# A DeltaNet trunk kernel: one weight panel's low part at each change of groups made by GpSimd instead of VectorE

### What is the reference?

```python
def gated_deltanet(h, w_in, conv_w, a_log, dt_bias, norm_g, w_o):
    proj = h @ w_in
    qkv, z, b, a = jnp.split(proj, [...], axis=-1)
    qkv = jax.nn.silu(causal_depthwise_conv(qkv, conv_w)).astype(jnp.float32)
    ...
    o = chunk_gated_delta_rule(q, k, v, beta, g)
    o = o * lax.rsqrt(jnp.mean(o * o, axis=-1, keepdims=True) + RMS_EPS) * norm_g.astype(jnp.float32)
    o = o * jax.nn.silu(z.astype(jnp.float32).reshape(bsz, seq, B_V_HEADS, B_HEAD_DIM))
    return o.reshape(bsz, seq, B_V_DIM).astype(h.dtype) @ w_o
```

### What was edited?

At the three changes of groups the low part of that one panel is made by GpSimd, behind the power of the second block's norm, with the same subtraction. VectorE skips it there, and waits for GpSimd's count before the panel that follows.

```diff
+        pool_low = [LIST[g] + AHEAD_LO[g][9] - 1 for g in range(GROUPS - 1)]
...
                 for b in range(TB):
                     rsqrt(r8[:, 4 * b:4 * b + 4], ss8[:, 4 * b:4 * b + 4], 4, "sq_ready", 2 * g + 1 + b, 1.0 / BH)
+                if g + 1 < GROUPS:
+                    n = pool_low[g]
+                    pool.wait_ge(hi_ready, n + 1)
+                    pool.wait_ge(lo_ready, n)
+                    pool.tensor_tensor(slot(wlo, n, SPLIT), slot(raw, n, RAW), slot(whi, n, SPLIT).bitcast(F32),
+                                       ALU.subtract).then_inc(lo_ready, 1)
...
                 dve.wait_ge(hi_ready, v + 1)
+                if v - 1 in pool_low:
+                    dve.wait_ge(lo_ready, v)
                 dve.tensor_tensor(slot(wlo, n, SPLIT), slot(raw, n, RAW), slot(whi, n, SPLIT).bitcast(F32),
                                   ALU.subtract).then_inc(lo_ready, 1)
...
                         if g + 1 < GROUPS:
                             projected_v(g + 1)
-                        ahead(9)
+                            lo_panels.n += 1
+                        else:
+                            ahead(9)
                         if g + 1 < GROUPS:
                             conv_taps(g + 1, 0, (2,))
```

### What does the profiler show before the change?

The page is one execution under the profiler, slowest core; times in us unless marked ns, Lnnn a source line. Parts: engine busy times, 40 slices in busy tenths (PEclk is TensorE's granted clock), DMA queues, the critical chain, the costliest instruction groups (busy, mean ns, idle before and its releaser), DMA issues.

```text
span 1522.6 us, 34574 instructions
## 1 busy us (share of the span) xinstructions
PE 1491.7 (98%) x15454; PEld 878.5 (58%) x15454; DVE 543.9 (36%) x773; ACT 370.3 (24%) x594; POOL 158.2 (10%) x167
## 2 busy tenths in 40 slices
PE   8999999999999998999999999999999999999997
PEld 6778888877777777634344345344344344444444
DVE  5755455576958675512022021021011201210221
ACT  5554443474646454200000000000000000000000
POOL 0100000123424232001000000010010010010000
PEclk9999999999999999999999999999999999999999
DMA  9337555543242305699999999999999999999991
GB/s 347 110 99 266 193 171 189 189 143 113 82 144 79 111 28 185 232 373 416 420 417 420 410 418 420 402 419 421 408 420 419 402 419 420 408 421 415 411 421 52
DMA packets 113097, 450.37 MB, mean 296 GB/s; under 512 B 11136, under 2 KB 42400, under 8 KB 82240
## 3 DMA queue, kind: packets, MB, share of 16 engines
q1 hardware_dynamic: 109424, 437.10, 73.2%
q0 software_dynamic: 3536, 11.14, 1.9%
HBM read 440.87 MB, written 7.34 MB: 294 GB/s over the span
## 4 chain that ended last, share of the span: by engine, by line
PE 92%; DVE 4%; ACT 2%; issue 1%; DMA 1%; SPq 0%; POOL 0%; POOLq 0%; DVEq 0%; ACTq 0%
PE banks L2097 38%; PE banks L2112 19%; PE banks L1561 8%; PE banks L1563 8%; PE banks L1562 8%; PE banks L2001 1%; PE banks L1977 1%; PE banks L1629 1%; DMA raw<-in_attn_w_qkv_dram 1%; DVE cvall L1234 1%; DVE wlo L1033 1%; PE banks L2049 1%; PE banks L1990 1%; PE banks L2011 1%; PE banks L1684 1%
## 5 line engine op out<-in xcount | busy, mean ns | idle before, releaser
L2097 PE MATMUL banks<-ring,xg 128*32 128x512 f32 (+1 forms) x6144 | 581.1, 539 | 0.0
L2097 PEld LDWEIGHTS banks<-ring,xg 128*32 128x32 f32 x6144 | 198.8, 110 | 369.8 <-issue 367.1
L2112 PE MATMUL banks<-ring,ehT 128*32 128x256 f32 x5376 | 293.0, 379 | 0.0
L1384 DVE TENSOR_TENSOR ehid<-banks,esil 64x1536 f32<-64x1536 f32 (+1 forms) x32 | 81.0, 2530 | 564.9 <-ACT esil L958 564.4
L2112 PEld LDWEIGHTS banks<-ring,ehT 128*32 128x32 f32 x5376 | 174.6, 110 | 120.0 <-issue 7.4
L958 ACT ACTIVATE esil<-banks 64x1536 f32<-64x1536 f32 (+1 forms) x32 | 39.4, 1277 | 698.1 <-PE banks L2097 698.1
L1033 DVE TENSOR_TENSOR wlo<-raw,whi 128x2048 fp32r<-128x2048 f32 x74 | 173.0, 2338 | 78.5 <-ACT whi L708 78.4
L1561 PE MATMUL banks<-whi,xhi 128*128 128x512 f32 x448 | 182.9, 408 | 3.1 <-DVE xlo L1125 1.9
L1563 PE MATMUL banks<-whi,xlo 128*128 128x512 f32 x448 | 175.3, 391 | 0.0
L1562 PE MATMUL banks<-wlo,xhi 128*128 128x512 f32 x448 | 174.9, 390 | 0.0
L708 ACT CAST whi<-raw 128x2048 fp32r<-128x2048 f32 x74 | 141.2, 1907 | 48.9 <-PE banks L1563 44.5
(11 more groups left out here) (328 smaller groups left out, 1179.3 us busy)
## 6 DMA issues: line engine op xcount, KB each, us to landing
ring<-in_moe_w_down_dram SPq DMA_DIRECT2D x112, 1024.0 KB, 10.9
ring<-in_moe_w_up_dram SPq DMA_DIRECT2D x64, 1024.0 KB, 12.1
ring<-in_moe_w_gate_dram SPq DMA_DIRECT2D x64, 1024.0 KB, 11.1
ring<-in_moe_w_gate_dram SPq DMA_DIRECT2D x64, 768.0 KB, 8.5
ring<-in_moe_w_up_dram SPq DMA_DIRECT2D x64, 768.0 KB, 9.9
raw<-in_dn_w_in_dram SPq DMA_DIRECT2D x16, 1024.0 KB, 5.1
raw<-in_ffn_w_gate_dram SPq DMA_DIRECT2D x22, 512.0 KB, 4.0
raw<-in_ffn_w_up_dram SPq DMA_DIRECT2D x22, 512.0 KB, 4.9
```

What stands on the lines that cost most here:

```text
L1384: i = dve.tensor_tensor(ehid[64 * s:64 * s + 64, 0:TILES * n_].rearrange("p (t k j) -> p t k j", t=TILES, k=k_), by_row(products, s), by_r ...
L2097: p_ = pe.matmul(bank[3 * s + t][TILE * q:TILE * (q + 1), 0:n_], xg[:, t, k, :], w[q // 2][:, s, q % 2, :], start=k == 0, stop=k == KT - 1)
L2112: i = pe.matmul(token_tile(6, t, q, 256), ehT[c][:, h_:h_ + TILE], w[:, at_:at_ + 256], start=c == 0 and m == 0 and k == 0 and t % 2 == 0, ...
```

### What were the times without the change?

| | |
|---|---|
| time, median of 3 runs | 1522.36 us (1522.28 to 1526.58) |
| the profiled execution's own time | 1524.39 us |
| its span | 1522.6 us |
| PE busy | 1491.7 us (98%) |
| DVE busy | 543.9 us (36%) |
| ACT busy | 370.3 us (24%) |
| POOL busy | 158.2 us (10%) |
| low parts of panels on DVE | 74, 173.0 us in all |
| chain that ended last | PE 92%, DVE 4%, ACT 2% |

### Did it help?

The kernel needs nearly the same time, 0.27% more.

The kernel with the change takes 1527.6 us (median of seven runs, 1525.62 to 1530.12) against 1523.87 us before (seven runs, 1522.28 to 1526.58): ratio 1.0027, 95% interval 1.0017 to 1.0036. It is slower by about 4 us (0.0027 x 1523.87 us = 4.1 us; the medians differ by 3.7 us). The span of the profiled execution went from 1522.6 to 1526.0 us.

A forecast was written before the change was run, and what follows sets the result against it. TensorE was taken to bound the kernel, VectorE little behind. Slip of 2.2 us less 1.01 us slack, about 1.2 to 1.8 us late, makes 3.6 to 5.4 us over three changes: 1526.5 us, between 1521.8 and 1530.0.

The forecast's parts named there:

- That the engines exclude each other when both read from SBUF: At each change of groups, GpSimd's subtraction shuts out VectorE's gate product until 392.5 or later; it ends near 393.2, not 391.1.
- That the 2.29 us removed were worth little: VectorE's subtraction of 2.29 us, removed three times, was mostly spent waiting for ScalarE's copies out of PSUM; gain 0.4 us at most.
- The length of the subtraction: GpSimd's subtraction of 2048 columns takes about 4.1 us, by 2.04 us for twice 512 columns, until 392.5 or later.
- The step from VectorE to TensorE: Taps slip about 2.2 us; 1.01 us of slack before E takes part; qk and TensorE come 1.2 to 1.8 us late.
- That the panel itself is in time and its late raw slot costs nothing: The low part GpSimd makes at each change of groups is ready in time, and its raw slot, freed late, costs nothing.
- That nothing gives the delay back: TensorE, busy with filling work, has no idle time later to give back the 3.6 to 5.4 us of three changes.
- The way to the other side: Gate product not shut out, as short instructions slip between; time stays at 1522.1 us. Chance within 0.3%: 0.52.

### Why the forecast of a small loss held, and where its sum was off

**The main cause.** GpSimd's subtraction keeps VectorE's gate product out. The product of `oall` and `otmp`, both in SBUF, went from 0.69 to 3.32 us at each of the three changes of groups and ended 0.55 us after GpSimd's subtraction of 4.61 us. That made TensorE about 1.25 us late per change, 3.77 us in all three, and the whole kernel 0.27% slower (0.17% to 0.36%). With the same subtraction begun only behind the gate product, the kernel took 1523.4 us against 1523.86 before (ratio 0.9995, 0.9986 to 1.0004) and the product was back at 0.69 us; with the subtraction nearly left out it took 1524.27 us (ratio 1.0000, 0.9991 to 1.0010).

**That the engines exclude each other when both read from SBUF** was taken from the trace of before, where a low part met two GpSimd multiplications and took 3.18 instead of 2.29 us, and a four-column scaling on GpSimd ended just behind a low part and took 1.07 us. It held: without a low part beside it the same scaling took 0.19 us. The runs add its limits. Instructions of VectorE with one of two full operands in PSUM were not touched: with GpSimd's subtraction running beside them, eight taps of the convolution took 3.33 us against 3.32 before. The Trainium skill says the same in "SBUF — State Buffer", sections "SBUF: two separate sides" and "Who interferes with whom": a VectorE instruction with two SBUF inputs contends with a GpSimd instruction that reads SBUF, the one issued first blocks the other for its whole length, and one with at most one SBUF input, outside the two-port modes, goes free. By that rule the gate product should wait to the end of the subtraction and the taps should not wait at all; the traces agree, with 3.32 and 3.33 us.

**That the 2.29 us removed were worth little**, 0.4 us at most, held. VectorE spent the freed time idle, 2.52 us, until ScalarE's copies out of PSUM came; its first tap began 0.26 us earlier. With the subtraction nearly left out on GpSimd too, the stretch over all three changes was 0.05 us shorter than before (190.77 against 190.82 us). Work that stands in the shadow of a wait brings nothing when it is taken away.

**The length of the subtraction was the term that was mis-sized**: 4.1 us were worked out from two multiplications of 512 columns in 2.04 us, and it took 4.61. Those multiplications had broadcast operands, and the subtraction reads two full ones; a quarter of it, 512 columns, took 1.29 us by itself. Whether the operands are the reason was not tried, as operation and output type differ too. The Trainium skill, "GPSIMD Engine Reference", section "Elementwise — side-by-side cycle accounting", gives 4497 ns for a two-operand addition of 2048 float32 and 2293 ns for VectorE. This trace agrees within 3%, with 4.61 and 2.29 us. Of the half microsecond 0.3 us reached the gate product, which ended at 393.50 us on the time scale of the trace before, not at 393.2 as forecast: the subtraction began 0.06 us earlier than forecast, and the product ended 0.55 us behind it and not its full 0.69. The forecast had allowed up to 1.8 us per change for a slower subtraction; the 1.25 us are near its lower end of 1.2.

**The step from VectorE to TensorE**, 2.2 us of slip less 1.01 us of slack (VectorE's wait for TensorE before the instruction that makes `E` from PSUM), 1.2 us late, held in size: the reduction behind the taps started 2.36 us late, `E` 1.27 us, and the steps read at the three changes are 1.25, 1.24 and 1.28 us. Where TensorE would stand still was seen in part only. At the first change it is late by 0.66 us already at the transposes of the outputs, which wait for the gate product itself, then by 0.85 and 1.56 us at two groups of transposes for the convolution's results, whose silu waits for the taps. The wait for qk, which the forecast named, is gone at the first two changes and fell from 1.71 to 0.99 us at the third.

**That the panel itself is in time and its late raw slot costs nothing** held: with the subtraction behind the gate product the low part was done 2.7 us later still, and the kernel was as fast as before (1523.4 us).

**That nothing gives the delay back** held: the kernel was 3.44 us behind just after the third change, 3.42 us ahead of the experts and 3.4 us at the end.

**The time itself**: 1526.5 us were forecast, 4.1 us over the 1522.36 then known. The change measured 1527.6 us, 3.7 us over a median of before that is 1523.87 us with more runs. The forecast gave 0.52 to a time within 0.3% and 0.45 to a slower one, and 0.27% is close to that border: that it fell on the likelier side is partly luck, and it is the steps in the traces that bear the mechanism out.

**The way to the other side**, that the gate product would not be shut out because short instructions slip between, does not happen within one instruction, but it does between two: with the subtraction cut into four quarters the gate product took 1.24 us and the kernel 1524.12 us (ratio 1.0000, 0.9991 to 1.0010).

### What carries over to other kernels?

Before work goes from VectorE to GpSimd, list what VectorE does in the time that GpSimd will need, and look for instructions with both operands in SBUF: each may be held up for the length of GpSimd's, and a waiting instruction is shown as a long one (here 3.32 us for 0.69), with no idle time before it. If such an instruction stands there, begin GpSimd's work behind it, where VectorE reads one operand from PSUM, or cut GpSimd's work into pieces shorter than the slack. And look first at what ended the wait behind the work that is taken away: here 6.9 us less on VectorE (3 x 2.29) brought no measurable time in any of the three placements.

### What did the runs show that was not expected?

Which engine gets its turn when both wait was open. With the subtraction cut into four quarters, GpSimd had its next quarter ready right behind the last, and VectorE's waiting gate product still got in between: it waited about 0.55 us (1.24 instead of 0.69), and the quarter beside it was shown with 1.74 us where the others took 1.28 or 1.29. The four quarters together took 5.48 us, 0.87 us more than in one piece. So here the exclusion was given up at the end of each instruction, and part of the cost moved to the engine that has the time for it.
